# Last attention group: mask moved to VectorE and the division to ScalarE; eight weight loads regrouped; third tile started amid the casts of Wk

## The edit

In the last group the matmul that adds the mask is gone: `mk` now runs there too, and `U` waits for it. `U` and `ut` get later planned places. The reciprocal of the division stays on VectorE; the multiplication with it becomes four ScalarE instructions (`ob_mul`), one for each head. Of the 16 loads of `Wg` and `w_ao` during the last group, the eight that bring the columns of the fifth to eighth chunk are left out there, and are issued as four larger ones (`w_next` 1) behind the loads of rows 768 to 1023 of `Wg`; the fifth chunk waits for them. At the start the norm, transposes and projection of the third tile get places amid the casts of Wk, whose pieces and matmuls become events of their own (`wk_cast`, `k0`). Some planned times at the end of retention move by 0.5 to 1.4.

```diff
@@ -131,10 +131,18 @@
             ev += [(p + 5.0, "x_sq", T), (p + 10.9, "x_rs", T), (p + 12.0, "x_sc", T), (p + 13.4, "x_dt", T)]
+        elif T == 2:
+            ev += [(b[0] - 0.2, "x_sq", T), (b[0] - 0.1, "x_rs", T), (b[0] + 0.05, "x_sc", T)]
         else:
...
                    (n + (10.4 if late else 3.3), "x_sc", T)]
-            ev += [(h, "x_tr", T), (h + 0.6, "x_cp", T)] if T <= NT else [(n + (11.6 if late else 4.5), "x_dt", T)]
+        if T < NT2 - 1:
+            if T == 2:
+                h = b[0] + 0.25
+            if T == 0:
+                ev += [(b[0] + x, "wk_cast", c) for c, x in enumerate((-0.5, -0.4, -0.1, 0.1))]
+                ev += [(b[0] + 0.1 * c, "k0", c) for c in range(4)]
+            ev += [(h, "x_tr", T), (b[0] - 0.3 if T == 1 else h + 0.6, "x_cp", T)] if T <= NT else [(n + (11.6 if late else 4.5), "x_dt", T)]
         ev += [(row_free(T), "x_in", T), (tab_free(T), "r_tab", T)]
@@ -159,7 +167,8 @@
             else:
-                ev += [(s + 12.3 + y, "qk_tr", T), (s + 13.0 + y, "qk_cp", T)]
+                y2 = y + (0.9 if T == NT2 - 1 else 0.0)
+                ev += [(s + 12.3 + y2, "qk_tr", T), (s + 13.0 + y2, "qk_cp", T)]
             ev += [(s + 3.75 + q, "v0", T), (s + 5.75 + q, "v1", T), (s + 8.3 + y, "g0", T),
@@ -167,14 +176,14 @@
                 ev += [(kq + 3.8, "w_first", 0), (kq + 5.8, "w_first", 1), (s + 5.6, "w_first", 3), (b[T - 2] + 3.0, "gains", 0)]
-                ev += [(f + 0.5, "s", T), (f + 1.7, "mt", T), (f + 6.4, "o", T), (s + 12.31, "exp_set", 0), (f + 0.4, "ones", 0),
-                       (18.0, "ut_zero", 0)]
+                ev += [(f + 0.5, "s", T), (f + 1.7, "mt", T), (f + 7.8, "o", T), (s + 12.31, "exp_set", 0), (f + 0.4, "ones", 0),
+                       (19.0, "ut_zero", 0)]
             late = {0: g + 0.0, 1: 0.0}[int(T >= NT2 - 2)]
...
             if T == NT2 - 2:
-                dt = (0.3, 2.9, 3.0, 4.3, 4.4, 7.5, 8.1)
+                dt = (0.3, 2.9, 3.0, 4.3, 4.4, 8.0, 8.6)
             if T == NT2 - 1:
-                dt = (7.4, 10.0, 10.1, 12.8, 12.9, 16.6, 17.2)
+                dt = (8.6, 11.2, 11.3, 13.8, 13.9, 17.6, 18.2)
             ev += [(late + x, w, T) for x, w in zip(dt, ("o_sq", "o_t", "o_pow", "o_rs", "rb", "rb_dt" if rb_by_dma(t) else "rb_tr", "rb_cp")) if w != "rb_cp" or not rb_by_dma(t)]
@@ -195,7 +204,7 @@
                 if g == 0:
-                    ev += [(at + 3.5 + 6.1 * n, *(("w_tro", n + 6) if n < 2 else ("w_part", n - 2))) for n in range(18)]
+                    ev += [(at + 3.5 + 10.5 * n, *(("w_tro", n + 6) if n < 2 else ("w_part", n - 2))) for n in range(10)]
                 for j in range(-1, TOK // span):
@@ -211,17 +220,15 @@
                         s = e + (LAG + 1.6 if q < 3 * NT - 1 else 7.0)
-                        ev += [(s, "S", q), (s + 0.5, "ex", q), (s + (4.5 if g else 3.4), "U", q), (s + (5.1 if g else 4.0), "ut", q)]
-                        if g:
-                            ev += [(s + 1.8, "mk", q)]
-                        if q == 2 * NT - 3:
-                            ev += [(s + 3.0, "am", 0)]
+                        w = 1.9 if g == 0 and q < 3 * NT - 1 else 0.0
+                        ev += [(s, "S", q), (s + 0.5, "ex", q), (s + 4.5 + w, "U", q), (s + 5.1 + w, "ut", q), (s + 1.8, "mk", q)]
                         if g == 1:
...
                         if g == 0:
-                            ev += [(s - (14.0 if j == 0 else 7.5), "mg_in", j), (s + 4.5, "ob", j), (s + 7.6, "ob_st", j)]
+                            ev += [(s - (14.0 if j == 0 else 7.5 if j == 1 else 4.5), "mg_in", j), (s + 5.6 + w, "ob", j), (s + 6.3 + 1.2 * w, "ob_mul", j),
+                               (s + 8.3 + 1.2 * w, "ob_st", j)]
                             if 8 <= j < 12:
-                                ev += [(at + 1.75 + LAG_DT + 0.01, "oT_part", j - 8)]
+                                ev += [(e + LAG_DT + 0.01, "oT_part", j - 8)]
                         q += 1
@@ -231,7 +238,7 @@
             if gi == 2:
-                ev += [(e - 1.85, "w_g67", 0), (e + 1.8, "w_g67", 1), (s + 0.6, "w_next", 2)]
+                ev += [(e - 1.85, "w_g67", 0), (e + 1.8, "w_g67", 1), (s + 0.55, "w_next", 1), (s + 0.6, "w_next", 2)]
         self.end = at
...
...
@@ -1019,20 +1023,18 @@
                     ins.then_inc(k.r_st, 1)
+        if what == "k0":
+            pe.wait_ge(k.w_ka, i + 1)
+            pe.wait_ge(k.w_kd, i + 1)
+            for U in range(2):
+                pe.wait_ge(*x_turned(k, U))
+                for c in (2 * i, 2 * i + 1):
+                    ins = pe.matmul((BK, BQ)[U][:], k.hT_pre[:, c, U * 128:(U + 1) * 128], k.Wk[:, c, :],
+                                    start=(c == 0), stop=(c == 7))
+                if i == 3:
+                    ins.then_inc(k.r_bk, 1)
         if what == "k":
-            if T == 1:
-                continue
-            if T == 0:
-                for c in range(0, 8, 2):
-                    pe.wait_ge(k.w_ka, c // 2 + 1)
-                    pe.wait_ge(k.w_kd, c // 2 + 1)
-                    for U in range(2):
-                        pe.wait_ge(*x_turned(k, U))
-                        for cc in (c, c + 1):
-                            ins = pe.matmul((BK, BQ)[U][:], k.hT_pre[:, cc, U * 128:(U + 1) * 128], k.Wk[:, cc, :],
-                                            start=(cc == 0), stop=(cc == 7))
-                        if c == 6:
-                            ins.then_inc(k.r_bk, 1)
+            if T <= 1:
                 continue
@@ -1134,19 +1136,12 @@
                     pe.wait_ge(k.b_E, 2 * (i - 1) + pr + 1)
-                added = i >= 2 * NT
-                if added:
-
-                    if i == 2 * NT:
-                        pe.wait_ge(k.c_am, 2)
-                    am = k.am[:, 256:512] if i == 2 * NT else k.am[:, 0:256]
-                    pe.matmul(k.ps[pr][:], k.ident[:], am.unsqueeze(1).to_broadcast([128, 2, 256]), start=True, stop=False)
                 for hh in range(2):
...
                         ins = pe.matmul(k.ps[pr][:, c0:c0 + 128], k.kst[(m - 1 + kk) % KR][:, h * 128:(h + 1) * 128],
-                                        k.qT[i % 3][:, h * 128:(h + 1) * 128], start=not added, stop=not added or c0 == 384)
+                                        k.qT[i % 3][:, h * 128:(h + 1) * 128], start=True, stop=True)
                 ins.then_inc(k.b_S, 1)
@@ -1155,10 +1150,7 @@
             for pr in range(2):
-                if i < 2 * NT:
-                    pe.wait_ge(k.b_P, i + 1)
-                else:
-                    pe.wait_ge(k.b_E, 2 * i + pr + 1)
+                pe.wait_ge(k.b_P, i + 1)
                 if i >= 1:
@@ -1180,7 +1172,7 @@
 
-            pe.wait_ge(k.w_g, 192)
+            pe.wait_ge(k.w_g, 96)
             pe.wait_ge(*((k.b_sq, ATT.n - 1), (k.b_vc, len(ATT.steps)))[i])
@@ -1203,7 +1195,7 @@
                 if i == 4:
-                    pe.wait_ge(k.w_gt[1], 32)
+                    pe.wait_ge(k.w_gt[1], 96)
                 w0 = which * 1024 + c0
@@ -1225,7 +1217,7 @@
             if i == 0:
-                pe.wait_ge(k.w_tao, 64)
+                pe.wait_ge(k.w_tao, 32)
                 pe.wait_ge(k.b_E, 6 * NT)
@@ -1363,17 +1355,11 @@
                 dst = k.hT_own[:, :, t * 128:(t + 1) * 128]
-            if T == 1:
-                continue
             act.wait_ge(k.n_tr, T + 1)
-            act.copy(out=dst, in_=k.ptb[0].rearrange("p (c t) -> p c t", c=8)).then_inc(k.n_hT, 1)
-            if T == 0:
-                for c in range(0, 8, 2):
-                    act.wait_ge(k.w_k32[c // 2], 16)
-                    act.copy(out=k.Wk[:, c, :], in_=k.wk32[:, c, :]).then_inc(k.w_ka, 1)
-                    if c == 2:
-                        act.wait_ge(k.n_tr, 2)
-                        act.copy(out=k.hT_pre[:, :, 128:256], in_=k.ptb[1].rearrange("p (c t) -> p c t", c=8)).then_inc(k.n_hT, 1)
+            act.copy(out=dst, in_=k.ptb[int(T == 1)].rearrange("p (c t) -> p c t", c=8)).then_inc(k.n_hT, 1)
+        if what == "wk_cast":
+            act.wait_ge(k.w_k32[i], 16)
+            act.copy(out=k.Wk[:, 2 * i, :], in_=k.wk32[:, 2 * i, :]).then_inc(k.w_ka, 1)
         if what == "kd" and T < NT:
@@ -1447,6 +1433,15 @@
             act.copy(out=k.vaug[i % VR][:, :, 0:128], in_=hv(k.zb[V_BANK[i]], 4, 128)).then_inc(k.b_vc, 1)
+        if what == "ob_mul":
+            act.wait_ge(k.m_rl, i + 1)
+            if i >= 2:
+                act.wait_ge(k.m_out[i % 2], 16 * (i // 2))
+            u = hv(k.mg[i % 2][:], 4, 132)
+            for h in range(4):
+                ins = act.activation(out=k.ob[i % 2][:, h * 128:(h + 1) * 128], in_=u[:, h, 0:128], func=AF.Copy,
+                                     scale=k.rl[i % 2][:, h:h + 1])
+            ins.then_inc(k.m_ob, 1)
         if what == "ex":
@@ -1544,10 +1539,9 @@
             scale_row(xn_of(k, T)[:], k.xt[x_slot(T)][:], T, k.gmix_b).then_inc(k.n_xn, 1)
-            if T == 1:
-                for c in range(1, 8, 2):
```

(33 more changed lines are left out.)

## The program it belongs to

```python
h  = RMSNorm(x)
z  = h @ W_in      # retention q/k/v/gate, three attention groups q/k/v, two merge gates
A  = chunkwise retention(z)                      # RMS norm, swish gate
# dilated causal sliding-window attention, (window, dilation) = (128,1),(512,4),(2048,16):
s = einsum('qhd,khd->hqk', q, k) * hd ** -0.5    # own block of 128 keys + the block before
s = where(valid, s, -inf)                        # valid: 0 <= dist <= 128
e = exp(s - max(s)); l = sum(e)
o = (e / l) @ v                                  # groups merged by their denominators
x  = x + W_o( sig(g_A) * (A @ W_A) + sig(g_B) * (Bt @ W_B) )
x  = x + W_down( relu(RMSNorm(x) @ W_up)^2 )
x  = x + sig(RMSNorm(x) @ W_pg) * (p @ W_pp)
```

## Baseline

| | before |
|---|---|
| time, median of 3 | 1467.12 us (lowest 1465.41) |
| profiled execution, time / span | 1466.67 / 1465.6 us |
| PE, DVE, ACT, POOL busy over the span | 1410.4, 671.7, 629.8, 737.3 us |
| 0 to 40 us: PE busy, DMA share | 19.59 us, 0.95 |
| 40 to 80 us: PE, POOL busy | 38.76, 31.04 us |
| 640 to 680 us (last group): PE, DVE, ACT, POOL busy | 38.27, 26.73, 31.73, 28.07 us |
| 640 to 680 us: DMA share | 1.00 |
| granted TensorE clock, all cores | 0.997 to 0.999 |

### Profiler output for the unedited kernel

The page is one execution under the profiler, slowest core; times in us unless marked ns, Lnnn a source line. Parts: engine busy times, 40 slices in busy tenths (PEclk is TensorE's granted clock), DMA queues, the critical chain, the costliest instruction groups (busy, mean ns, idle before and its releaser), DMA issues.

```text
span 1465.6 us, 26303 instructions; the slowest of 8 cores (1457.6 to 1465.6 us)
## 1 busy us (share of the span) xinstructions
PE 1410.4 (96%) x7308; PEld 704.2 (48%) x7308; DVE 671.7 (46%) x1043; ACT 629.8 (43%) x2170; POOL 737.3 (50%) x753
## 2 busy tenths in 40 slices
PE   4999999999999899899999999999999999999998
PEld 1445554556665455444444444444444444444443
DVE  3646787565666677666323333302302302302554
ACT  4844444467777788677322222231031031033222
POOL 3747777767767677676312212363063063065454
PEclk9999999999999999999999999999999999999999
DMA  9994465936556988989951221779033033002444
GB/s 258 221 185 98 87 123 123 136 81 122 124 110 128 165 173 160 173 156 161 153 126 49 46 66 43 131 128 144 0 58 58 1 58 58 1 15 39 124 120 123
DMA packets 239485, 158.44 MB, mean 108 GB/s; under 512 B 159600, under 2 KB 217072, under 8 KB 239344
## 3 DMA queue, kind: packets, MB, share of 16 engines
q1 hardware_dynamic: 194800, 108.88, 32.3%
q0 software_dynamic: 44544, 47.88, 24.0%
HBM read 148.09 MB, written 19.14 MB: 114 GB/s over the span
## 4 chain that ended last, share of the span: by engine, by line
PE 84%; DMA 4%; DVE 3%; ACT 3%; issue 3%; POOL 2%; SPq 1%; ACTq 0%; DVEq 0%; POOLq 0%
PE pz L941 48%; PE ps L941 24%; PE pt L941 3%; DMA sb_qT<-sb_qkf 2%; PE po L941 2%; ACT sb_E L1463 1%; POOL sb_kf L1809 1%; DMA sb_wk<-w_in 1%; PE ps L1148 1%; PE po L1168 1%; DVE sb_qkf L1625 1%; ACT pz L1433 1%; DVE sb_tA L1612 1%; PE po L1169 1%; PE po L1010 0%
## 5 line engine op out<-in xcount | busy, mean ns | idle before, releaser
L941 PE MATMUL pz<-sb_wb,sb_hT_own 128*128 128x512 bf16 x1384 | 319.4, 379 | 2.4 <-ACT sb_v L1392 1.4
L1778 POOL TENSOR_TENSOR sb_aT<-sb_rl 128x512 bf16<-128x512 f32 x128 | 133.6, 1046 | 242.9 <-ACT sb_rl L1343 242.7
L941 PE MATMUL ps<-sb_wdn,sb_aT 128*128 128x512 bf16 x1024 | 223.6, 379 | 0.0
L941 PE MATMUL pz<-sb_actT,sb_wu 128*128 128x512 bf16 x1024 | 221.8, 379 | 0.9 <-ACT sb_rl L1343 0.9
L1343 ACT ACTIVATE sb_rl<-pz 128x512 f32<-128x512 f32 x128 | 76.4, 597 | 312.4 <-PE pz L941 308.3
L941 PEld LDWEIGHTS pz<-sb_wb,sb_hT_own 128*128 128x128 bf16 x1384 | 149.0, 111 | 128.2 <-issue 4.3
L1702 DVE TENSOR_TENSOR sb_x_t<-ps,sb_x_t 128x512 f32<-128x512 f32 x64 | 44.3, 692 | 264.1 <-PE ps L941 264.1
L941 PEld LDWEIGHTS pz<-sb_actT,sb_wu 128*128 128x128 bf16 x1024 | 100.1, 98 | 121.9 <-issue 1.3
L941 PEld LDWEIGHTS ps<-sb_wdn,sb_aT 128*128 128x128 bf16 x1024 | 100.2, 98 | 120.8
L1899 POOL TENSOR_TENSOR sb_qkf<-sb_tA,sb_tB 128x512 bf16<-128x512 f32 x69 | 98.1, 1422 | 74.6 <-DVE sb_tB L1614 71.5
L1463 ACT ACTIVATE sb_E<-ps,sb_rsK 128x128 bf16<-128x128 f32 x384 | 104.5, 383 | 40.8 <-PE ps L1148 40.8
(11 more groups left out here) (220 smaller groups left out, 2163.4 us busy)
## 6 DMA issues: line engine op xcount, KB each, us to landing
sb_tab<-atabs SPq DMA_DIRECT2D x69, 128.0 KB, 3.9
scr_att<-sb_ut SPq DMA_DIRECT2D x32, 264.0 KB, 3.2
sb_wb<-w_in POOLq DMA_DIRECT2D x8, 1024.0 KB, 22.1
sb_xt<-x_own SPq DMA_DIRECT2D x16, 512.0 KB, 3.9
sb_wu<-w_up POOLq DMA_DIRECT2D x8, 1024.0 KB, 15.2
sb_wdn<-w_down POOLq DMA_DIRECT2D x8, 1024.0 KB, 19.6
y<-sb_ot SPq DMA_DIRECT2D x15, 512.0 KB, 3.0
sb_wb<-w_in POOLq DMA_DIRECT2D x24, 256.0 KB, 5.0
```

The source lines that it names most:

```text
L941: ins = pe.matmul(out, l, r, start=(i == 0), stop=(i == n - 1))
L1778: pool.tensor_tensor(out=k.aT[:, j, tg * 512:(tg + 1) * 512], in0=k.rl1[u % 2][:], in1=k.rl1[u % 2][:], op=ALU.mult).then_inc(k.e_aT, 1)
```

## A guess before measuring

The prediction took the kernel to be bound mostly by TensorE where the change acts. Its terms, -2 - 1 + 0.5 - 3 = -5.5 us, gave 1461.5 us, between 1455 and 1468 us.

## Measured

The kernel now needs 1.2% more time.

The kernel after takes 1484.95 us (median), the kernel before 1466.26 us beside it; the ratio is 1.012, with a 95% interval of 1.0104 to 1.0137. The change makes the kernel about 18 us slower. In some executions the cores of one die run at a lower granted clock; ratios and means here take only executions, or cores of a die, without it.

What follows compares the result with a forecast made beforehand.

Steps and rivals of the forecast that it cites:

- The mask matmuls are worth 7.0 us, of which about 2 come through.: Last attention group: dropping 32 mask matmuls of 0.22 us cuts a step from 6.92 to 6.8 us, about 2 us gained.
- VectorE's mask is free, as it was busy 26.73 of 40 us.: Last group: VectorE gains the mask, 0.75 to 0.96 us, loses a multiplication of 0.84 us, at no cost.
- ScalarE's step is 6.75 to 6.92 us with the division, which takes 1.1 to 1.28 us.: Last group: four multiplications moved to ScalarE make its step 6.92 us at worst, 6.75 us if tightly packed.
- The prediction's way to the other side: ScalarE limits the last group, 4.8 us more; late weights eat the start's gain; about 1473 us, no separate chance given.
- Fewer loads beside the DMA transposes may give back 1 us.: Last group: fewer weight loads beside the DMA transposes of q may give back another 1 us.
- The loads should land before the fifth chunk: Behind the last scores: the later gate columns' loads should land before the fifth chunk, with no term in the sum.
- a possible 4 us for `w_ao`: Behind the last scores, part of the slower case: 4 MB of weights read there arrive some 4 us late for `w_ao`.
- The third tile starts 3 us earlier, and that carries through.: Kernel start: third tile starts near 25 instead of 28.62 us; TensorE nearly full afterwards, so 3 us carry to the end.
- The last step loses about 0.5 us.: Last step: its product waits for a mask, costing about 0.5 us.

## Review

### Why the prediction was wrong

Forecast were 1461.5 us (1455 to 1468), 5.5 us faster; measured 1484.95 against 1466.26 us, 1.2% slower. **The main cause of the slower time is two new waits of TensorE. In the last attention group it waits for the transposed q (12.2 us against 1.4, mean over the cores), because the sums on VectorE and the division on ScalarE both came to stand ahead of the scaling of q; the group, from its first to its last scores, takes 8.8 us more although 7.0 us of matmuls are gone. Behind the group it waits for `w_ao`, whose load now stands behind four more: 6.2 us more in the mean, and on the slowest core 10.8 us, of which 7.8 are plain waiting.** The remaining 2.5 us lie mostly ahead of the last group (1.7 us); their cause was not isolated.

1. **"The mask matmuls are worth 7.0 us, of which about 2 come through."** The 0.22 us of one matmul was right, and a step that waits for nothing does take 6.2 us in place of 6.9. The step that failed is that the saving was set against busy times alone. With nothing but the mask moved from TensorE to VectorE, and the sums placed as in the other two groups, the group took 103.3 us against 102.6 on the same cores. TensorE idled 12.1 us in it instead of 6.2: 4.1 us more for the transposed q, 1.8 us more for the masked exponentials, which with the rest makes 5.9 us; slower matmuls took 1.8 us more. TensorE was busy 38.27 of 40 us before, but two chains over the other engines ended hardly earlier than it.

2. **"VectorE's mask is free, as it was busy 26.73 of 40 us."** This is the step that failed most. VectorE has the time, but it runs its instructions in program order. The change puts the sums, which wait for TensorE's late product, between q's products and q's scaling. The scaling then falls beside GpSimd's work and takes 1.27 us in the mean, 2.38 us in one step, instead of 0.68, and the transposed q comes late. When the later places of the product, the sums, the division and its store were added to a kernel with the mask on VectorE and nothing else changed, its group went from 103.3 to 121.5 us and the wait for q to 20 to 25 us on every core; with the merged rows (the sums of the other groups) also loaded later, as the change has it, the group took 113.2 us. With the mask left on TensorE and the sums at their old places, the later places of the division and the merged rows cost nothing (102.0 us).

3. **"ScalarE's step is 6.75 to 6.92 us with the division, which takes 1.1 to 1.28 us."** The size was nearly right, 1.28 to 1.34 us, and ScalarE did not become full: it was busy 94 of the group's 111 us (78 of 102 before). The step that failed is that the division was counted as busy time only; what counts is what it stands ahead of. With the mask back on TensorE and the sums at their old places, but the division on ScalarE and the loads regrouped, the group took 108.1 us. With the division on VectorE and the loads of before it took 102.0. In the first of these ScalarE divides ahead of the squares for q's norm, VectorE waits 10 to 11 us for the factor of the norm, and TensorE 6.6 us for q. With the later places taken out of the changed kernel, ScalarE divides first and takes the exponentials after it, TensorE waits 14.7 us for them, and the group still takes 109.4 us. With the division back on VectorE and the later places kept it takes 108.8 us. So the later places and the division each keep the group above 108 us without the other, and undoing either brought only about 2 us of group and nothing measurable in the time of the kernel (1.1 and 1.3% above before, the change itself 1.2%). The prediction's way to the other side, a full ScalarE with 4.8 us of stacked waits, had the right engine and the wrong reason.

4. **"Fewer loads beside the DMA transposes may give back 1 us."** Right in direction, too small: with all 16 loads put back into the group, it grew from 111.1 to 114.7 us. Whether by the DMA transposes, as the prediction has it, or by the time that GpSimd spends issuing the loads, was not separated; the median time from issue to landing of q's transposes went from 4.3 to 4.7 us (mean over the cores), and VectorE's scaling of q from 1.27 to 1.80 us.

5. **"The loads should land before the fifth chunk"; the opposite was named as a possible 4 us for `w_ao`.** The fifth chunk did not wait. But the same queue carries `w_ro`, `w_o` and `w_ao` behind the four new loads. Before, 5,120 KB landed from 701.6 to 744.1 us, which is 120 KB per us; 2,048 KB more at that rate are 17 us, and `w_ao` had 754.9 - 744.1 = 10.8 us to spare. This could have been worked out from the profile of before. After, it landed 25 us later: its issue came 7 us later, and from issue to landing it took 18 us more. The Trainium skill, DMA: Bandwidth & Descriptors, section "Two DMAs through the same engine are not ordered", says that within one queue of one DMA engine descriptors start in order; the trace agrees in so far as the last issued, `w_ao`, lands last. With the loads put back, the stretch from the first matmul with `w_ro` to the first with `w_o`, which holds the wait for `w_ao`, was 8.6 us on every core, as before. Still the whole kernel gained nothing that could be told (ratio to the kernel before 1.010 against 1.012), as the group took 3.6 us of it back.

6. **"The third tile starts 3 us earlier, and that carries through."** The third tile starts 2.1 us earlier in the mean (25.9 to 23.8 us), the fourth 0.4 us (31.6 to 31.1), the fifth 0.1 us. Nothing carries: the last matmul over the earlier tokens comes at 83.6 us before and 83.7 us after. Core 0 of the kernel after shows how it is lost:

```profile
21.93 1.06 ACT L1351 ACTIVATE sb_xnG<-sb_xt 128x1024 bf16<-128x1024 f32 x1 [1.45 <-DMA sb_xt<-x_pre]
...
22.54 3.02 PE L945 MATMUL pz<-sb_wb,sb_hT_pre 128*128 128x512 bf16 x8 [2.31 <-DVE sb_rtB L1520]
...
24.35 3.23 DVE L1511 SCALAR_TENSOR_TENSOR sb_xnG<-sb_xt,sb_rs,sb_gmix_b 128x1024 bf16<-128x1024 f32 x1 [1.96 <-POOL sb_rs L1744]
...
31.20 2.97 PE L945 MATMUL pz<-sb_wb,sb_hT_pre 128*128 128x512 bf16 x8
```

The third tile's projection starts at 22.54 us on this core (23.95 before), but the fourth tile's row comes by DMA only for 21.93 us (20.86 before), is normed until 27.6 us (27.2), and its projection starts at 31.20 us (29.45). The matmuls ahead of it also run at half speed: the granted clock from 25 to 30 us is 0.50, before 0.83. The term rested on one core's start, the slowest core's, where the gain held in part (last matmul 86.3 to 84.0 us); other cores lost up to 3.3 us.

7. **"The last step loses about 0.5 us."** It did not show: from the last scores to the first matmul with `w_ro` both kernels take the same time in the mean, 49.6 and 49.7 us.

### What to carry to other kernels

Before work is taken from the busiest engine, follow each chain over the others that ends at it, and note by how much it ends early: the gain is no more than that. Here TensorE was busy 38.27 of 40 us and taking 7.0 us of matmuls away gained nothing. An instruction moved in the order of an engine that runs in order moves everything behind it too, so look at what comes to stand in front of the instruction that feeds the critical engine, and what runs beside it: the scaling of q took 0.68 us ahead of GpSimd's work and 2.38 us beside it. For a load that is moved behind an event, sum the bytes of all that follow it in its queue, divide by the rate that the trace shows for the same queue there, and compare the landing of the last with the time it is wanted.

### What the runs showed of the hardware

- One VectorE instruction (128x512, both inputs in SBUF) took 0.68 us ahead of GpSimd's work and up to 2.96 us beside it; in the row shown it took 2.38 us and ended 0.56 us after GpSimd's second instruction, which had started after it. Where the scaling started first, GpSimd's addition took 1.51 us instead of 1.27.
- A wait of 7.8 us cost TensorE more than itself: behind it eight matmuls took 3.62 us instead of 1.89 us at a granted clock of 0.53, and the clock of that 40 us stretch was 0.87. Waits of 2 to 3.5 us within the group went with 0.96, where it had been 1.00; in the whole group the slower matmuls took some 4.7 us.
- The same start of the kernel differs by up to 5 us from core to core in one execution (last matmul over the earlier tokens at 81.2 to 86.3 us before), so a gain of 2 us there can't be read from one core.
